# Attention values stored without their ones column, half of them on chip at a time, and the sample loads moved to another queue

### Which function is being tuned?

```python
# layer 1 (trunk, cut): one shared K/V, queries for three dilated groups
kv = ((x * (1 + kv_sc) + kv_sh) @ p['w_kv']).reshape(B, T, 2, KV_HEADS, HEAD_DIM)
k_new = partial_rotary(kv[:, :, 0], pos)
v_new = kv[:, :, 1]
k_all = jnp.concatenate([k_buf.astype(k_new.dtype), k_new], axis=1)
v_all = jnp.concatenate([v_buf.astype(v_new.dtype), v_new], axis=1)
...
# dilated_core, for each (win, dil) of ((128, 1), (512, 4), (2048, 16)):
offs = jnp.arange(win // dil + 1, dtype=jnp.int32) * dil
idx = q_rows[:, None] - offs[None, :]
...
s = jnp.einsum('bqhrd,bqjhd->bqhrj', q[:, :, gi].astype(jnp.float32), kg) * scale
m = s.max(-1, keepdims=True)
p = jnp.exp(s - m)
l = p.sum(-1, keepdims=True)
outs.append(jnp.einsum('bqhrj,bqjhd->bqhrd', p, vg) / l)
lses.append(m[..., 0] + jnp.log(l[..., 0]))
...
wgt = jax.nn.softmax(jnp.stack(lses), axis=0)
```

### What does the change do?

The projection phase stores the values to DRAM straight from the buffer of K and V, without the column of ones; the copy on GpSimd into a second buffer goes, and the buffer of K and V is reused only when all five stores of a tile have landed. The attention phase writes the column of ones once by a memset and loads, for each pass and group, only the two heads of the pass, in two transfers with rows of 64 elements; the second pass overwrites the first one's. The output buffers go from eight to four. The loads of the sample's queries, keys and values move from GpSimd's queue to SyncE's, ahead of the first output store (queries and keys) and behind that of unit 31 (values). The identity matrix is loaded after the first group.

```diff
         kc = x[0:HD].rearrange("p t n -> p (t n)")[:, 0:2 * KVH * NP].rearrange("p (a h n) -> p a h n", a=2, h=KVH)
         hh = A.sb("hh", [P, 2, KC, NT])
         kv = A.sb("kv", [P, 2, 512])
-        vo = A.sb("vo", [P, 2, KVH, HD + 1])
         tmp = A.sb("tmp", [P, 4, KVH, 8])
         kn = A.sb("kn", [HD, 2, KVH, P])
         raw = A.sb("raw", [P, NT])
...
         s_kvp = A.sem("kv_product")
         s_kve = A.sem("kv_evacuated")
         s_kvr = A.sem("kv_rotated")
-        s_one = A.sem("ones_written")
-        s_vo = A.sem("values_with_ones_ready")
-        s_vos = [A.sem(f"values_with_ones_stored{i}") for i in range(2)]
         s_kt = A.sem("k_transposed")
         s_kn = A.sem("k_copied")
         s_kvs = [A.sem(f"kv_stored{i}") for i in range(2)]
...
                     if t < TILES:
                         sp.dma_start(T["k_prompt"][r, :], kv[:, j, 0:256]).then_inc(s_kvs[j], 16)
                         sp.dma_start(T["v_prompt"][r, :], kv[:, j, 256:512]).then_inc(s_kvs[j], 16)
-                        sp.wait_ge(s_vo, t + 1)
                         for g, d in enumerate(DIL):
                             dst = T["v_d"][g].rearrange("(c n) f -> n c f", c=d)[t * P // d:(t + 1) * P // d]
-                            sp.dma_start(dst, vo[:, j].rearrange("p h x -> p (h x)")).then_inc(s_vos[j], 16)
+                            sp.dma_start(dst, kv[:, j, 256:512]).then_inc(s_kvs[j], 16)
                         sp.wait_ge(s_kn, t + 1)
                         sp.dma_start(T["k_d"][0, :, :, r].rearrange("h d n -> d h n"), kn[:, j]).then_inc(s_kns[j], 16)
                     else:
...
 
             @block.gpsimd
             def _(pool):
-                pool.memset(vo[:, :, :, HD:HD + 1], 1.0).then_inc(s_one, 1)
-                pool.wait_ge(s_one, 1)
-                for t in range(TILES):
-                    pool.wait_ge(s_kve, t + 1)
-                    if t >= 2:
-                        pool.wait_ge(s_vos[t % 2], 48 * (t // 2))
-                    pool.tensor_copy(vo[:, t % 2, :, 0:HD], kv[:, t % 2, 256:512].rearrange("p (h d) -> p h d", h=KVH)).then_inc(s_vo, 1)
                 for n in range(NCH):
                     pool.wait_ge(s_e, n + 1)
                     dst = T["qr_d"][n * P:(n + 1) * P, :] if n < NR else T["qp_d"][(n - NR) * P:(n - NR + 1) * P, :]
...
                 pool.dma_start(T["qs_d"], qs[:]).then_inc(s_qd, 16)
                 pool.wait_ge(s_qd, 16)
                 pool.wait_ge(s_kcs, 32)
-                pool.wait_ge(s_kvs[0], 16 * (2 * 4 + 2))
-                pool.wait_ge(s_kvs[1], 16 * 2 * 4)
-                for j in range(2):
-                    pool.wait_ge(s_vos[j], 48 * TILES // 2)
+                pool.wait_ge(s_kvs[0], 16 * (5 * 4 + 2))
+                pool.wait_ge(s_kvs[1], 16 * 5 * 4)
                 for j in range(2):
                     pool.wait_ge(s_evs[j], 16 * NCH // 2)
                     pool.wait_ge(s_kns[j], 16 * TILES // 2)
...
                     r = P if t < TILES else NS
                     act.wait_ge(s_kvp, t + 1)
                     if t >= 2:
-                        act.wait_ge(s_kvs[t % 2], 16 * 2 * (t // 2))
-                        act.wait_ge(s_vo, t - 1)
+                        act.wait_ge(s_kvs[t % 2], 16 * 5 * (t // 2))
                         act.wait_ge(s_kt, t - 1)
                     act.activation(kv[0:r, t % 2, :], pm[0:r, t % 2, :], ACT.Copy).then_inc(s_kve, 1)
                 for n in range(NR):
...
     OFF = [sum(NK[:g]) for g in range(NG3)]
     ALL = sum(NK)
     W1 = HD + 1
-    OB = 8
+    OB = 4
     on_act = lambda u: units[u][4] == 1 and u % 2 == 1
     first = {(p, g): min(u for u in range(U) if units[u][0:2] == (p, g)) for p in range(2) for g in range(NG3)}
     last = {(p, g): max(u for u in range(U) if units[u][0:2] == (p, g)) for p in range(2) for g in range(NG3)}
...
         mk = A.sb("mk", [P, 3, 2 * P])
         q = A.sb("q", [P, NG3, REP, NP])
         k = A.sb("k", [P, NG3, NP])
-        v = A.sb("v", [P, NG3, TILES, KVH, W1])
+        v = A.sb("v", [P, NG3, TILES, 2, W1])
         S = A.sb("S", [P, 3, 4, 2 * P])
         PT = A.sb("PT", [P, 2, 2, 512])
         nm = A.sb("nm", [P, NG3 * TILES, 2, 2, REP])
...
         ps_t = A.ps("ps_t", [P, 2, 512])
         ps_o = A.ps("ps_o", [P, 2, 512])
         s_k = A.sem("constants_loaded")
+        s_one = A.sem("ones_written")
         s_qk = [A.sem(f"q_k_loaded{g}") for g in range(NG3)]
         s_v = [A.sem(f"v_loaded{g}") for g in range(NG3)]
         s_st = [A.sem(f"unit_stored{x}") for x in range(OB)]
...
                             src = T[t].rearrange("(g x) n -> g x n", g=NG3)[g][h * REP * d:(h + 1) * REP * d, :]
                             sp.dma_start(q[hl * HD + at:hl * HD + at + d, g], src.rearrange("(r d) n -> d r n", r=REP)).then_inc(s_qk[g], 16)
                     sp.dma_start(k[:, g], T["k_d"][g].rearrange("h d n -> (h d) n")[p * P:(p + 1) * P, :]).then_inc(s_qk[g], 16)
-                    if p == 0:
-                        sp.dma_start(v[:, g].rearrange("p b h x -> p b (h x)"), T["v_d"][g].rearrange("(b p) f -> p b f", p=P)).then_inc(s_v[g], 16)
+                    if p:
+                        pe_.wait(sp, f"o{last[0, g]}")
+                    else:
+                        sp.wait_ge(s_one, 1)
+                    for hl in range(2):
+                        c = (2 * p + hl) * HD
+                        src = T["v_d"][g].rearrange("(b p) f -> p b f", p=P)[:, :, c:c + HD]
+                        sp.dma_start(v[:, g, :, hl, 0:HD], src).then_inc(s_v[g], 16)
+
+                def sample_rows(cache, new, sem):
+                    for g, d in enumerate(DIL):
+                        n = NK[g] - 1
+                        src = T[cache].rearrange("x (k s) d -> x k s d", s=d)[:, PAST // d - n:, 0, :]
+                        for r in range(REP):
+                            sp.dma_start(KV[r::REP, OFF[g]:OFF[g] + n], src).then_inc(sem, 16)
+                            sp.dma_start(KV[r::REP, OFF[g] + n], T[new].rearrange("b (h d) -> (b h) d", h=KVH)).then_inc(sem, 16)
+
+                def sample_queries():
+                    for b in range(NS):
+                        for at, d, base in ((0, ROT, 0), (ROT, PASS, QR)):
+                            src = T["qs_d"][b, base:base + NG3 * H * d].rearrange("(g h d) -> h g d", g=NG3, h=H)
+                            sp.dma_start(sq[b * H:(b + 1) * H, :, at:at + d], src).then_inc(s_sq, 16)
 
                 sp.dma_start(mk[:], T["k_masks"].rearrange("m p n -> p m n")).then_inc(s_k, 16)
+                load(0, 0)
                 sp.dma_start(ident[:], T["k_ident"]).then_inc(s_k, 16)
-                for g in range(NG3):
-                    load(0, g)
+                load(0, 1)
+                load(0, 2)
+                sample_queries()
+                sample_rows("cache_k", "k_sample", s_sk)
                 for n in range(U // 2):
                     p, g, b, _, _, _ = units[2 * n]
                     dv_.wait(sp, f"ev{2 * n + 1}")
...
                     for gg in range(NG3):
                         if 2 * n + 1 == last[0, gg] + 4:
                             load(1, gg)
+                    if 2 * n + 1 == last[0, 1]:
+                        po_.wait(sp, "dot1")
+                        sample_rows("cache_v", "v_sample", s_sv)
                 sp.dma_start(T["nm_d"].rearrange("(u p) x -> p u x", p=P), nm[:].rearrange("p u a h r -> p u (a h r)")).then_inc(s_ml, 16)
                 dv_.wait(sp, "sz")
                 sp.dma_start(T["zs_d"].rearrange("b (h d) -> (b h) d", h=H), z[:]).then_inc(s_sz, 16)
...
 
             @block.gpsimd
             def _(pool):
-                def sample_rows(cache, new, sem):
-                    for g, d in enumerate(DIL):
-                        n = NK[g] - 1
-                        src = T[cache].rearrange("x (k s) d -> x k s d", s=d)[:, PAST // d - n:, 0, :]
-                        for r in range(REP):
-                            pool.dma_start(KV[r::REP, OFF[g]:OFF[g] + n], src).then_inc(sem, 16)
-                            pool.dma_start(KV[r::REP, OFF[g] + n], T[new].rearrange("b (h d) -> (b h) d", h=KVH)).then_inc(sem, 16)
-
-                for g in range(NG3):
-                    pool.wait_ge(s_qk[g], 80)
-                    pool.wait_ge(s_v[g], 16)
-                for b in range(NS):
-                    for at, d, base in ((0, ROT, 0), (ROT, PASS, QR)):
-                        src = T["qs_d"][b, base:base + NG3 * H * d].rearrange("(g h d) -> h g d", g=NG3, h=H)
-                        pool.dma_start(sq[b * H:(b + 1) * H, :, at:at + d], src).then_inc(s_sq, 16)
-                sample_rows("cache_k", "k_sample", s_sk)
+                pool.memset(v[:, :, :, :, HD:W1], 1.0).then_inc(s_one, 1)
                 pool.wait_ge(s_sq, 16 * 2 * NS)
                 pool.wait_ge(s_sk, 16 * 2 * REP * NG3)
                 for g in range(NG3):
...
                     po_.wait(pool, before)
```

(10 more changed lines are left out.)

### What does the profiler show before the change?

One profiled execution on the slowest core, in us unless ns is written; L12 is line 12 of the kernel. 1 busy time (PEld: TensorE's weight loads), 2 busy tenths in 40 slices (PEclk: granted clock), 3 DMA queues, 4 the chain that ended last, 5 costly groups with the idle time before them and its releaser, 6 DMA issues. The chain is left out here.

```text
span 4083.2 us, 71369 instructions
## 1 busy us (share of the span) xinstructions
PE 3346.0 (82%) x27000; PEld 1940.9 (48%) x27001; DVE 1597.8 (39%) x3182; ACT 1005.0 (25%) x1584; POOL 639.7 (16%) x495
## 2 busy tenths in 40 slices
PE   5499997799897593899996598996995874999874
PEld 1166653688887352333332245664885441333321
DVE  0210010576677585222221732001675764222226
ACT  0000011332321220344332100012663211343322
POOL 0000000332323022000000100000680321000001
PEclk9799988799998696999998698998997986999997
DMA  9962213111211636799996631224764536999995
GB/s 396 379 271 73 82 63 122 65 40 48 69 40 42 223 119 252 275 358 400 397 399 235 248 88 52 74 76 93 187 163 142 166 140 251 381 399 398 394 358 211
DMA packets 366385, 833.86 MB, mean 204 GB/s; under 512 B 35502, under 2 KB 123840, under 8 KB 360409
## 3 DMA queue, kind: packets, MB, share of 16 engines
q1 hardware_dynamic: 276876, 485.28, 34.9%
q0 software_dynamic: 61856, 244.44, 15.3%
q10 hardware_dynamic: 27408, 100.66, 6.4%
HBM read 667.97 MB, written 166.56 MB: 204 GB/s over the span
## 5 line engine op out<-in xcount | busy, mean ns | idle before, releaser
L2070 PE MATMUL moe_ps_h<-experts_w_in,moe_xT 128*64 x1472 | 660.8, 606 | 72.4 <-DVE moe_lane L2214 35.8
L2073 PE MATMUL moe_ps_h<-moe_lane,moe_xT 128*64 128x512 f32 x1472 | 660.9, 607 | 0.0
L2070 PEld LDWEIGHTS moe_ps_h<-experts_w_in,moe_xT 128*64 128x64 f32 x1472 | 200.5, 140 | 489.7 <-issue 489.7
L2666 PE MATMUL qkv_ps<-qkv_hh,projections_wr 128*128 128x352 f32 (+1 forms) x1152 | 347.6, 466 | 22.1 <-DVE qkv_qsT L2617 19.6
L2070 PE MATMUL moe_ps_y<-experts_w_out,moe_hT 128*64 x768 | 343.1, 600 | 18.8 <-ACT moe_lane L2148 18.8
L438 PE MATMUL mix_ps<-first_mix,first_wr 128*128 128x344 f32 x1152 | 336.2, 455 | 22.0 <-issue 22.0
L2073 PE MATMUL moe_ps_y<-moe_lane,moe_hT 128*64 128x512 f32 x768 | 343.1, 600 | 0.0
L2148 ACT ACTIVATE moe_lane<-experts_w_in 128x1024 f32 x190 | 200.0, 1055 | 568.7 <-SPq L1985 225.4
L2214 DVE COPY moe_lane<-experts_w_in 128x1024 f32 x190 | 130.1, 695 | 453.7 <-SPq L1985 197.0
L2666 PEld LDWEIGHTS qkv_ps<-qkv_hh,projections_wr 128*128 128x128 f32 x1152 | 225.5, 196 | 141.4 <-DVE qkv_qsT L2617 20.1
L438 PEld LDWEIGHTS mix_ps<-first_mix,first_wr 128*128 128x128 f32 x1152 | 220.7, 192 | 137.0 <-issue 24.3
(11 more groups left out here) (414 smaller groups left out, 5451.7 us busy)
## 6 DMA issues: line engine op xcount, KB each, us to landing
experts_w_in<-in_moe_w_in_dram SPq DMA_DIRECT2D x116, 2048.0 KB, 22.5
experts_w_out<-in_moe_w_out_dram POOLq DMA_DIRECT2D x58, 2048.0 KB, 13.9
ada_w<-in_ada_w_dram SPq DMA_DIRECT2D x32, 1536.0 KB, 21.7
moe_X<-t_xs_d ACTq DMA_DIRECT2D x52, 512.0 KB
t_proj_d<-mix_ev POOLq DMA_DIRECT2D x48, 516.0 KB
experts_w_in<-in_moe_w_in_dram ACTq DMA_DIRECT2D x6, 4096.0 KB, 13.6
t_ysl_d<-moe_y ACTq DMA_DIRECT2D x48, 512.0 KB, 7.5
wkv_raw<-t_proj_d SPq DMA_DIRECT2D x40, 516.0 KB
```

Source lines behind the costliest of these rows:

```text
L2070: ins = pe.matmul(out[column(0), half], lhsT[:, k, column(0)], rhs, start=start and i == 0, stop=stop and i == 1)
L2073: ins = pe.matmul(out[column(1), half], lhsT[:, k, column(1)], lane[:, q % LANE, i], start=start and i == 0, stop=stop and i == 1)
L2666: ins = pe.matmul(ps[n % 2][:, s, 0:hi - lo], wr[:, n % 4, k, :], hh[:, 0, k, lo:hi], start=(k == 0), stop=(k == KC - 1))
```

### What were the times without the change?

| | before |
|---|---|
| median of 3 runs | 4084.98 us (4068.78 to 4088.36) |
| profiled execution, its own time | 4084.98 us |
| span of the profile | 4083.2 us |
| busy PE / DVE / ACT / POOL | 82% / 39% / 25% / 16% |
| DMA queue q1 (SyncE and ScalarE), q0 (GpSimd) | 34.9% / 15.3% of the 16 engines' span |
| HBM read / written | 667.97 MB / 166.56 MB |

### Did it help?

New time over old: 1.0164, so slower.

| | before | changed kernel |
|---|---|---|
| median, runs beside each other | 4086.67 us (4068.78 to 4088.57, 4 runs) | 4152.89 us (4149.01 to 4158.10, 4 runs) |
| ratio to before | | 1.0164, 95% interval 1.0139 to 1.0188 |
| span of the profiled execution | 4083.2 us | 4154.6 us |
| attention phase: first issue of its loads to first issue of the next phase | 2816.88 to 3124.24, 307.4 us | 2812.05 to 3192.82, 380.8 us |

The changed kernel is slower by 66 us. In the profiled executions the attention phase alone is 73.4 us longer, which is the whole difference of the spans (71.4 us) and 2 us more: ahead of it the changed kernel was 4.8 us earlier, 4.1 us of which were there when the projection phase began, ahead of anything that the change touches, and behind it it was 2.8 us longer.

The account below looks back on a forecast made before the run. The prediction saw the change acting at the start of attention, chiefly through SyncE's queue delaying the first output store with four buffers. Sum: 4085 + 4 + 24 + 5 = 4118 us, between 4086 and 4146; chance of slower 0.67.

Parts of the forecast that it names:

- No change in the projection phase: Projection stage: nothing expected; the KV buffer copy recurs every 7.3 us, released by TensorE, and the dropped GpSimd copy was off the path.
- A later start of 4 us: Start of attention: the identity matrix, which TensorE waits for, stands behind the first value loads (0.5 MB); 4 us later.
- The first wait: Attention, fifth pair's copy-out: VectorE needs store 0 near 2880, it lands near 2907; stall up to 27 us, taken as 24.
- Later queueing: Attention, SyncE's queue: sample values and later value loads ahead of output stores cost perhaps 5 us more.
- The sample's chain off the path: Attention, GpSimd: the sample chain starts earlier; its last folds began at 3026.5 and took 30.6 us, off the path.
- The forecast's other side: Attention: halved value loads end the backlog before about 2860, only the later start lost; about 4086 us; within 0.5%: chance 0.24.

### Why the prediction had the cause and half of the size

**Main cause.** The changed kernel took 4152.89 us, 66 us more than the kernel before, because VectorE waited 58.1 us in three places for output stores, and the units ran slower for a while behind each wait. In the trace SyncE's queue issued its transfers in program order; with the sample loads moved there it spent 43.8 us on the sample's queries and keys before the first output store, and 27 us on its values before another, and four output buffers do not bridge such gaps. The third wait, 10.8 us behind the loads of pass 1, hangs on the buffers: with eight buffers cut to four in the kernel before, and nothing else, 8.5 us of it were there. With the sample loads back on GpSimd's queue the time was 4098.89 us (before: 4079.21), with eight buffers back 4111.33 (4079.21), and with both back 4083.47 (4083.86), the kernel before within 0.2%.

**No change in the projection phase: right.** The prediction said that the GpSimd copy of the values was off the path and that the value stores would land in time. The copy into the buffer of K and V still comes every 7.30 us and is released by TensorE.

**A later start of 4 us: right.** The prediction put it on the identity matrix, now behind the first value loads. The first scores came 24.9 us after the phase's first load instead of 21.0, and the wait before them ends with the identity matrix.

**The first wait, forecast at 24 us: right place and cause, too small.** The prediction expected the store of the first pair of units to land near 2907 us of the span and the fifth pair's copy to be due near 2880, and took 3 us off for smaller value loads. The store landed near 2910, the copy was due near 2876 (in the kernel before it came at 2877, and the copies began 1.1 us earlier in the changed one), and the smaller loads gave nothing back: the wait added 34.5 us, and 34.1 us where the values kept their old, whole loads and only the buffers and the sample loads were changed. The value loads of one pass are a quarter of a megabyte each, two a group, in 256-byte pieces instead of one of 1.04 MB, and landed after 19.2 us in the median instead of 24.3; issuing the last of them took 7.9 us of the queue, where the last of the old loads had taken 0.7. The Trainium skill, page DMA: Bandwidth & Descriptors, section Specifications, says that transfers under 512 bytes do not reach line rate. The trace has twice the packets under 512 bytes (69822 instead of 35502) and is in keeping with it in that a quarter of the bytes needed four fifths of the time to land; but both stood in a backlog of other loads, so the rate itself is not isolated here. With the value handling alone left of the change the time was 1.0004 of before. Beside four buffers and the moved sample loads the value handling made the attention phase 14.4 us longer (380.8 instead of 366.4 us), 3.8 us of it by the later start; how much of the rest is the small pieces' doing is not shown.

**The lower clock after the wait: missing from the sum.** TensorE sat idle for 32 us, and when it went on its granted clock was 0.50 (1.2 GHz): the same eight transposes took 1.94 us instead of 1.09. By the copy of unit 12 the units had lost 6.0 us more, and 2.3 and 4.5 us behind the two later waits, 12.8 us in all. In the kernel before with four buffers and the sample loads moved, where TensorE sat idle for 31.8 us, the lower clock lasted some 8 us instead of 17, and the first of these losses was 1.4 us instead of 6.0. So the units' filling up again accounts for little of it, and the rest went with the clock.

**Later queueing, forecast at 5 us: the term that failed most.** It measured 29.2 us. The prediction gave no working for its "perhaps 5 us". The units of that stretch have only one key block, and a pair of them needs 4.15 us instead of 7.65, so four buffers bridge 17 us there, while the values took 27 us of the queue; that wait and the slow pace behind it came to 13.9 us. The loads of pass 1 came right behind them, and the next store landed 12 us after its issue began: one more wait of 10.8 us, with 4.5 us behind it. The bridge has to be counted in the pace of the stretch where the gap lies.

**Not in the prediction: the old queue was already late.** The prediction gave the cut to four buffers no price of its own. The kernel before with nothing but four buffers instead of eight took 4105.56 us instead of 4079.21. The prediction took 2856.5, the start of the first store's row, as the store's issue; that issue lasted 16 us, until 2872.5, behind the loads.

**The sample's chain off the path: right.** It ended its folds at 3112 us, 74 us ahead of the last unit's copy.

The sum of the forecast's terms was 33 us. The medians rose by 66 us, above the range's upper end of 4146 us, and the attention phase of the profiled execution by 73.4 us: 3.7 of later start instead of 4, 34.5 of first wait instead of 24, 6.0 of slow pace behind it instead of nothing, and 29.2 of later queueing instead of 5. The forecast's other side, nothing lost but the later start, was put at about 4086 us, where its own terms give 4085 + 4 = 4089; as the wait came, nothing hangs on it.

On the queue itself the Trainium skill, page DMA: Bandwidth & Descriptors, section Issuing engines are not separate DMA queues, says that starting transfers from several engines saves only the issuing sequencer's time, "which is usually small relative to the DMA itself". Here it was not small for what stood behind: the forty loads of the sample's queries and keys held SyncE's sequencer for 43.8 us, and with all sample loads back on GpSimd's queue the loss was 46 us smaller. Not all of these 43.8 us are the cost of starting transfers: the issues were in part held up behind a backlog (one took 8.1 us), and from 2880 to 2911 the DMA engines moved 248 GB/s. The section also says that all transfers share the same engines. One wait of 11 us stayed when the values came through GpSimd's queue, which is in keeping with that, but the loads of pass 1 stand ahead of that store as well, and no run here separates the two.

### What carries over to other kernels?

Before a load goes to another queue, list what stands behind it there, and compare the time until those transfers are issued with what their buffers bridge: buffers times the pace of that very stretch, not of the phase. Two resources that cover the same gap, the order in a queue and the number of buffers, should not be cut in one step; here either one put back alone brought 34 or 46 of the 66 us, and both brought all. A wait can cost more than its length, as the work behind it runs at the lower clock for a while; what it costs does not follow from how long the wait was (table below), so it has to be read from the trace.

### What did the runs show of the hardware?

- The first issues of the attention phase on SyncE's queue took 0.4 to 0.7 us each in the kernel before; behind a backlog, with the DMA engines busy all the time, an issue took up to 16 us: 15.97 us for the first output store before, 7.93 us for the last value load of pass 0 after. The start of such a row says little about when the transfer leaves.
- In the changed kernel the delay of the first output store was in its issue, not in its landing: issued at 2908.0, it landed within 3 us. It can be the other way round: with four buffers in the kernel before, the store behind the loads of pass 1 was issued in 0.34 us and landed after 21.9 us.
- After 32 us without work TensorE's granted clock was 0.50 over the 16 us from 2912 to 2928, with TensorE busy for 15.1 of them, and 0.99 in the stretch from 2930 to 2950.
- How long the granted clock stayed at 0.50 behind a wait did not follow the wait's length, and the time lost behind the wait went with it:

| first long wait for a store, in the kernel with | wait added | TensorE idle | clock at 0.50 from its first matmul | lost behind the wait |
|---|---|---|---|---|
| the whole change | 34.5 us | 32.2 us | some 17 us | 6.0 us |
| four buffers and the sample loads moved | 34.1 us | 31.8 us | some 8 us | 1.4 us |
| the change, but eight buffers | 10.3 us | 9.2 us | some 20 us | 8.2 us |
| four buffers alone | 8.2 us | 5.8 us | some 10 us | 2.3 us |
